# Value operands of 128 columns in a two-layer hybrid decoder trunk

### What is the reference?

```python
# even layer: compressed, selected and window branches, gated and summed (8 heads, 2 groups of K and V)
o_s = jnp.einsum('bgrtk,bgtkd->btgrd', p_s, v_sel)
o_w = jnp.einsum('bgrts,bsgd->btgrd', p_w, v_win)
o = g[..., 0:1] * o_c + g[..., 1:2] * o_s + g[..., 2:3] * o_w
# even layer: indexer-selected attention (8 heads share one K and one V)
o = jnp.einsum('bhtk,btkd->bthd', p, v_sel)
# odd layer: latent attention (8 heads, each with its own K and V)
o = jnp.einsum('bhts,bshd->bthd', p, v)
```

### What was edited?

In the even layer each value operand gets 128 columns: the 64 of its group or head in the half where its output belongs, and zeros in the other half. So two heads add into all 128 partitions of the bank, and the second one closes the sum; the indexer's heads are taken in pairs, both heads of a pair in turn for each query tile. The zeros are set once by VectorE, and ScalarE copies the value rows in halves. In the latent attention the operand is the value columns of both heads of a pair; each head gets a PSUM bank of its own, of which only the 64 partitions of the head are kept, so that there are eight evictions of 64 partitions on each engine instead of four of 128.

```diff
-    even += [("dsa", h, i) for h in range(B_HEADS) for i in range(NT)]
+    even += [("dsa", h + e, i) for h in range(0, B_HEADS, 2) for i in range(NT) for e in range(2)]
...
+    v_pad = [[ev_v[:, 0, :, :], view_rows(step[0])], [ev_v[:, 1, :, :], view_rows(step[1])],
+             [ev_v[:, 2, :, :], view_rows(sq[1])]]
...
-                     v=[ev_v[:, b, j, DH * g:DH * g + DH] for j in range(i + 1)],
-                     out=(h % 4, slice(DH * g, DH * g + DH), q), opens=False, closes=b > 0,
+                     v=[v_pad[b][g][:, j, :] for j in range(i + 1)],
+                     out=(h % 4, slice(0, P), q), opens=False, closes=n == 3,
...
-                     v=[ev_v[:, 2, j, 0:DH] for j in range(i + 1)], parts=[(0, w, ev_strip[g % 4][:, off:off + w], None)],
-                     out=(4 + h // 2, slice(e, e + DH), q), mask=taken_mask[:, i - 1, 0:w] if i else None)
+                     v=[v_pad[2][h % 2][:, j, :] for j in range(i + 1)],
+                     parts=[(0, w, ev_strip[g % 4][:, off:off + w], None)], opens=h % 2 == 0, closes=h % 2 == 1,
+                     out=(4 + h // 2, slice(0, P), q), mask=taken_mask[:, i - 1, 0:w] if i else None)
...
-                     v=[mla_v[:, j, DH * h:DH * h + DH] for j in range(i + 1)],
-                     parts=[(0, w, od_causal[:, off:off + w], None)], strip=None)
+                     v=[mla_v[:, j, P * (h // 2):P * (h // 2) + P] for j in range(i + 1)],
+                     parts=[(0, w, od_causal[:, off:off + w], None)], strip=None, out=(h, slice(0, P), q))
...
+    def out_rows(phase, f):
+
+        if JOBS[phase][0][0] != "mla":
+            return slice(0, P), f
+        return slice(DV // 2 * (f % 2), DV // 2 * (f % 2) + DV // 2), f // 2
...
+            def copy_half(key, k, dst, frm, to):
+
+                n = TURN[key] + k
+                act.wait_ge(turned, n + 1)
+                src = bank[B_T[n % 2]][:].rearrange("p (i t) -> p i t", i=NT)[:, :, frm:frm + DH]
+                return act.activation(dst[:, :, to:to + DH], src, ACT.Copy)
...
-                        act.activation(h_hi[:, f, :], src, ACT.Copy).then_inc(hi_done, 1)
+                        rows, chunk = out_rows(phase, f)
+                        act.activation(h_hi[rows, chunk, :], src[rows, :], ACT.Copy).then_inc(hi_done, 1)
...
+                copy_half("vg", 0, v_pad[2][1], 0, DH)
                 copy_rows("vg", 0, ev_v[:, 2, :, :], NT)
...
-                copy_rows("ev_v", 0, ev_v[:, 0, :, :], NT)
-                copy_rows("ev_v", 1, ev_v[:, 1, :, :], NT)
+                act.wait_ge(pad_zero, 5)
+                for b in range(2):
+                    copy_half("ev_v", b, v_pad[b][0], 0, 0)
+                    copy_half("ev_v", b, v_pad[b][1], DH, DH).then_inc(rows_done, 1)
...
+                for tile, at_ in ((v_pad[0][0], DH), (v_pad[0][1], 0), (v_pad[1][0], DH), (v_pad[1][1], 0), (v_pad[2][1], 0)):
+                    dve.memset(tile[:, :, at_:at_ + DH], 0.0).then_inc(pad_zero, 1)
...
                 dve.wait_ge(idx_added, (NT - 1) * IDX_HEADS)
+                dve.memset(v_pad[2][0][:, :, DH:P], 0.0).then_inc(pad_zero, 1)
```

More of the change, by code:

```diff
@@ L133, in put, with view_rows @@
             return t
+    def view_rows(t):
+        return t[:].rearrange("p (i d) -> p i d", i=NT)
     keep = Region(base)
@@ L337, in build @@
     cmp_done = sem("cmp_done")
+    pad_zero = sem("pad_zero")
     gate_exp = sem("gate_exp")
@@ L392, in build @@
     for name, k in [("pre0", 8), ("pre1", 16), ("ev_o", 8), ("mem0", 8), ("pre2", 8), ("xo0", 4), ("pre3", 16),
-                    ("pre4", 16), ("pre5", 16), ("cq", 2), ("ckv", 1), ("od_o", 4), ("mem1", 8), ("pre6", 8),
+                    ("pre4", 16), ("pre5", 16), ("cq", 2), ("ckv", 1), ("od_o", C_HEADS), ("mem1", 8), ("pre6", 8),
                     ("xo1", 4), ("pre7", 16)]:
@@ L416, in kind_of @@
         off = T - P - P * i
-        e = DH * (h % 2)
-        s = dict(blocks=i + 1, rows=P, w=w, mask=None, k_lo=None, scale=-DH ** -0.5,
-                 out=(h // 2, slice(e, e + DH), q))
+        s = dict(blocks=i + 1, rows=P, w=w, mask=None, k_lo=None, scale=-DH ** -0.5)
         s.update(opens=True, closes=True, turns=True)
@@ L1068, in even_mixer @@
                 pe.wait_ge(k_lo_pool, 2)
+                pe.wait_ge(pad_zero, 6)
                 attention(0)
@@ L1182, in odd_mixer @@
                 attention(3, {SUB_AT * (h + 1): lambda h=h: turn_sub(h) for h in range(D_HEADS)})
-                pe.wait_ge(lo_done, SPLIT["od_o"] + 4)
+                pe.wait_ge(lo_done, SPLIT["od_o"] + C_HEADS)
                 pe.wait_ge(sub_lo, D_HEADS)
@@ L1364, in output_leaves @@
                     act.wait_ge(pv_done, infos[s]["turn"] + 1)
-                    src = bank[B_O[f % 2]][:]
+                    src = bank[B_O[f % 2]]
                     if phase == 2:
-                        act.activation(diff_o[:, f, :], src, ACT.Copy).then_inc(diff_out, 1)
-                        act.activation(diff_sq[:, f, :], src, ACT.Square).then_inc(sub_sq, 1)
-                    else:
-                        act.activation(h_hi[:, f, :], src, ACT.Copy).then_inc(hi_done, 1)
+                        act.activation(diff_o[:, f, :], src[:], ACT.Copy).then_inc(diff_out, 1)
+                        act.activation(diff_sq[:, f, :], src[:], ACT.Square).then_inc(sub_sq, 1)
+                    else:
+                        rows, chunk = out_rows(phase, f)
+                        act.activation(h_hi[rows, chunk, :], src[rows, :], ACT.Copy).then_inc(hi_done, 1)
                 for s in range(len(infos) + OUT_AT + 1):
@@ L1382, in memory @@
             def memory(n, split_key):
-                act.wait_ge(lo_done, SPLIT[split_key] + (KC if n == 0 else 4))
+                act.wait_ge(lo_done, SPLIT[split_key] + KC)
                 act.dma_start(mem_sb[:], a["mem"]).then_inc(aux_in, 16)
@@ L1809, in low @@
                     f = infos[s]["out"][0]
+                    rows, chunk = out_rows(phase, f)
                     dve.wait_ge(hi_done, SPLIT[OUT_KEY[phase]] + f + 1)
-                    dve.tensor_tensor(h_lo[:, f, :], bank[B_O[f % 2]][:], h_hi[:, f, :].bitcast(F32),
+                    dve.tensor_tensor(h_lo[rows, chunk, :], bank[B_O[f % 2]][rows, :], h_hi[rows, chunk, :].bitcast(F32),
                                       ALU.subtract).then_inc(lo_done, 1)
```

### Where does the old version spend its time?

The page is one execution under the profiler, slowest core; times in us unless marked ns, Lnnn a source line. Parts: engine busy times, 40 slices in busy tenths (PEclk is TensorE's granted clock), DMA queues, the critical chain, the costliest instruction groups (busy, mean ns, idle before and its releaser), DMA issues.

```text
span 2400.3 us, 32890 instructions
## 1 busy us (share of the span) xinstructions
PE 2298.9 (96%) x11598; PEld 1896.6 (79%) x11598; DVE 1233.0 (51%) x2367; ACT 541.6 (23%) x1306; POOL 1359.6 (57%) x843
## 2 busy tenths in 40 slices
PE   6999999999999899999999999999889989999997
PEld 5888888676768788888888888888666878888886
DVE  5545314767767556553246545124465755645323
ACT  2110003216751441110021000012345244111000
POOL 5666665461137547666657666667330754766662
PEclk9999999898999999999999999999989999999998
DMA  5433332310023213333323333323210321333331
GB/s 195 159 97 96 94 94 65 110 62 16 21 71 106 71 36 114 96 96 90 97 86 97 96 96 91 91 90 102 66 36 31 106 71 36 114 96 96 90 97 51
DMA packets 62145, 205.60 MB, mean 86 GB/s; under 512 B 6815, under 2 KB 9247, under 8 KB 61652
## 3 DMA queue, kind: packets, MB, share of 16 engines
q1 hardware_dynamic: 55312, 187.86, 25.6%
q10 hardware_dynamic: 6724, 16.29, 2.0%
HBM read 201.98 MB, written 8.70 MB: 88 GB/s over the span
## 4 chain that ended last, share of the span: by engine, by line
PE 89%; DVE 6%; ACT 2%; issue 1%; POOL 1%; DMA 0%; SPq 0%; ACTq 0%; POOLq 0%; DVEq 0%
PE bank L727 25%; PE bank L729 25%; PE bank L728 25%; PE bank L996 5%; PE bank L979 2%; PE bank L965 2%; PE bank L962 1%; DVE h_lo L1589 1%; POOL sq_sum L621 1%; PE bank L1046 1%; PE bank L755 1%; PE bank L963 1%; DVE bank L1650 1%; PE bank L779 1%; DVE x_res L1658 0%
## 5 line engine op out<-in xcount | busy, mean ns | idle before, releaser
L597 POOL TENSOR_TENSOR w_lo<-w_raw,w_hi 128x1024 fp32r<-128x1024 f32 (+1 forms) x358 | 867.0, 2422 | 29.9
L727 PE MATMUL bank<-h_hi,w_hi 128*128 128x512 f32 (+1 forms) x2136 | 803.2, 376 | 29.0 <-DVE h_lo L1589 12.2
L728 PE MATMUL bank<-h_lo,w_hi 128*128 128x512 f32 (+1 forms) x2136 | 796.6, 373 | 0.0
L729 PE MATMUL bank<-h_hi,w_lo 128*128 128x512 f32 (+1 forms) x2136 | 796.3, 373 | 0.0
L595 POOL TENSOR_SCALAR w_hi<-w_raw 128x1024 fp32r<-128x1024 f32 (+1 forms) x358 | 383.0, 1070 | 728.9 <-PE bank L729 575.4
L727 PEld LDWEIGHTS bank<-h_hi,w_hi 128*128 128x128 f32 x2136 | 407.6, 191 | 106.6 <-issue 14.8
L729 PEld LDWEIGHTS bank<-h_hi,w_lo 128*128 128x128 f32 x2136 | 407.3, 191 | 69.4
L728 PEld LDWEIGHTS bank<-h_lo,w_hi 128*128 128x128 f32 x2136 | 407.9, 191 | 68.3
L729 PE MATMUL bank<-act_hi,w_lo 128*128 128x512 f32 (+1 forms) x792 | 295.2, 373 | 0.0
L728 PE MATMUL bank<-act_lo,w_hi 128*128 128x512 f32 (+1 forms) x792 | 292.4, 369 | 0.0
L727 PE MATMUL bank<-act_hi,w_hi 128*128 128x512 f32 (+1 forms) x792 | 291.9, 369 | 0.0
(11 more groups left out here) (253 smaller groups left out, 2417.3 us busy)
## 6 DMA issues: line engine op xcount, KB each, us to landing
w_raw<-in_w_up SPq DMA_DIRECT2D x176, 512.0 KB, 3.6
w_raw<-in_w_down SPq DMA_DIRECT2D x64, 448.0 KB, 3.3
w_raw<-in_w_down SPq DMA_DIRECT2D x32, 512.0 KB, 3.5
w_raw<-in_w_ev_in SPq DMA_DIRECT2D x19, 512.0 KB, 3.6
w_raw<-in_w_xkv SPq DMA_DIRECT2D x16, 512.0 KB, 3.5
w_raw<-in_w_od_in SPq DMA_DIRECT2D x16, 512.0 KB, 3.6
bias_line_rows<-bias_lines ACTq DMA_DIRECT2D x1, 6400.0 KB
ev_strip<-bias_line_rows ACTq DMA_DIRECT2D x16, 256.0 KB, 3.1
```

The lines of the kernel that those rows point to most:

```text
L597: pool.tensor_tensor(w_lo[j][:, 0:cols], raw[j][:, 0:cols], w_hi[j][:, 0:cols].bitcast(F32), ALU.subtract).then_inc(split_done, 1)
L727: pe.matmul(out, w_hi[j][:, w], hi, start=first, stop=False)
L728: pe.matmul(out, w_hi[j][:, w], lo, start=False, stop=False)
L729: return pe.matmul(out, w_lo[j][:, w], hi, start=False, stop=last)
```

### How long did it take before?

| what | value |
|---|---|
| time, median of 3 runs | 2396.91 us (2395.08 to 2403.14) |
| the profiled execution, its span | 2400.3 us |
| PE busy | 2298.9 us (96%) |
| DVE busy | 1233.0 us (51%) |
| ACT busy | 541.6 us (23%) |
| POOL busy | 1359.6 us (57%) |
| chain that ended last | PE 89%, DVE 6%, ACT 2% |
| of it, the value products (L996) | 5% |
| value products, 64 columns, even layer | x480, weight load 137 ns, matmul 273 ns (medians) |
| value products, 64 columns, latent | x160, weight load 137 ns, matmul 273 ns |
| value products, 128 columns, cross-attention | x128, weight load 192 ns, matmul 275 ns (minimum of the load 190 ns) |

### What was predicted before the run?

TensorE was taken to set the pace in both stretches (busy 166.0 of 168 us and 55.9 of 59 us). Removing 27 us there less 7 us of deductions gave 20 us, and with some shorter waits about 2375 us, range 2366 to 2385.

### Did it help?

The edit saved 1.3% of the run time.

The kernel takes 2369.89 us after the change (median of 4 runs, 2368.36 to 2370.87), against 2395.99 us before in the same measurement: 26.1 us less by the medians, a ratio of 0.989. The measurement's own ratio is lower, 0.987 with a 95% interval of 0.9853 to 0.9887, which is 31 us less (27 to 35). Runs of one kernel scatter by more than these differ (25 later runs of the kernel before lie at 2393 to 2397 us or at 2400 to 2405 us), so the saving is known only as some 26 to 31 us.

What follows compares the result with a forecast made beforehand.

Steps and rivals of the forecast that it cites:

- the price of a narrow group: Even and latent attention, TensorE: each group of narrow passes costs about 0.10 us on the way in, 0.11 us out.
- what VectorE would take back: Indexer's heads, even layer: VectorE, already busy for 127.2 of 168 us, becomes the limit in parts; 4 us taken off.
- The mechanism: Even and latent attention: 64-column value operands cost TensorE time entering and leaving each group and save none per pass.
- wider loads stay hidden: 640 wider weight loads (0.190 against 0.137 us) stay behind the pass before; otherwise 34 us more, about 2404 us.
- The 2 us taken off next to the compressed branch: Even attention: groups next to the compressed branch keep an operand of 64 rows or columns, so 2 us less is saved.
- some waits to become shorter: Some waits may shorten as well, place not named; no size of its own beside the 20 us sum.
- The 1 us for copies and zeroing: Ahead of the attention: the added copies and zeroing cost 1 us, taken off the saving.
- The latent evictions: Latent attention: four extra evictions per engine fall into idle time, VectorE being busy for 39.9 of 59 us; no cost.
- the saving on TensorE: 96 groups in the even layer and 32 in the latent attention, 0.21 us each: 20 us and 7 us, together 27 us.
- the deductions: Taken off the 27 us: 2 us by the compressed branch, 4 us for VectorE, 1 us for copies and zeroing; 7 us.

### Where the prediction was right, and the terms in which it failed

The main cause: in these kernels TensorE lost about 0.3 us for every group of 64-column value products between loads of 128 columns, at the steps into the group and out of it, and the change takes these steps away from the even and the latent attention. With the 64-column operands put back (and, in the even layer, the opening and closing of sums that goes with them), the kernel was as slow as before (2401.94 us against 2402.16 us on the same chip, ratio 1.0005, interval 0.999 to 1.0019), and TensorE's busy time in these two stretches returned to 222.81 us from 184.75 us (222.77 us before the change).

The step of the prediction that failed is the size of two terms: the price of a narrow group (the passes of one head's value product for one query tile, 64 columns wide), put at 0.21 us where 0.30 us were measured, and what VectorE would take back, put at 4 us where TensorE's idle time grew by 11.0 us. The mechanism held.

- **The mechanism was right.** The forecast said that a narrow group costs time on the way in and on the way out, that a narrow pass is no shorter than a wide one, and that wider loads stay hidden. All three hold: eight wide passes take 0.89 us, 0.112 us each, and the wide load (192 ns) starts 0.11 us ahead of its matmul while the pass before still runs. With widths that alternate inside a group, the eight passes took 1.45 us instead of 0.89 us, although half of them stayed wide: the loss goes with the steps between widths. It is not one of every load of 64 columns, as the transposes of the compressed branch show (last section). The Trainium skill ("TensorE: Matmul & The Clock Gate", in Part 3, "The mechanism") says that a weight load is pulled ahead of running matmuls when it goes to other rows of the array or to a background weight buffer, and a few lines on that it overlaps them only when the rows differ. The second statement doesn't fit this trace, since the wide loads go to the same 128 rows as the passes that they run under; the first can hold, though no run here shows the buffer.
- **The price per group was sized too low: 0.21 us forecast, 0.30 us measured** (TensorE's busy time fell by 38.0 us in 128 groups, of which up to some 3 us can be the clock's, as TensorE ran at half its clock for 17.1 us of the even attention before and 10.2 us after; from step to step the latent passes give about 0.32 us: 0.09 ahead of the group, 0.05 in its first pass, 0.09 behind it and 0.10 in the first logit pass, less 0.003 for each pass between). The forecast measured the way out up to the start of the logits that follow. In the latent attention the loss goes on inside them: the same two logit passes of 384 tokens took 0.91 us behind a narrow group and 0.81 us behind a wide one. In the even attention, where 96 of the 128 groups lie, it sits ahead of them: the logits of the query heads started 0.20 us behind the last narrow pass and start 0.03 us behind the last wide one (medians), where the forecast took 0.11 us for a wide pass. The missing term is about 0.10 us a group either way. The row of the latent logits stood among those read, but no wide counterpart was put beside it, and no row of the even attention was read at all.
- **The 2 us taken off next to the compressed branch were not lost.** Where 15 narrow groups followed the 64-column transposes of that branch, the step from the last transpose to the first value pass fell from a median of 0.201 to 0.110 us, as elsewhere. What kept its 0.20 us is the branch's own product with 64 rows, which the change leaves alone.
- **VectorE's share was too small: 4 us forecast, about 11 us measured.** TensorE's idle time in the two stretches grew from 8.0 to 19.0 us. In the even attention the transposes now wait 7.1 us for the scaled probabilities of the indexer's heads (0.8 us before). With VectorE scaling only one column of each tile, this wait was 2.1 us, and the distance between narrow and wide operands in the two stretches grew from 29.1 to 35.7 us, close to the 38.0 us that TensorE shed. The scaling explains about half: with full work TensorE was idle for 9.0 us more with wide operands than with narrow ones (19.0 against 10.0 us), with light work still for 4.5 us more (9.4 against 4.9 us), behind VectorE's other work. The forecast also counted on some waits to become shorter, without a row for it; they became longer.
- **The 1 us for copies and zeroing doesn't show.** The first logits of the even attention start at 537.61 us before and 538.57 us after, but kernels with the same copies and zeroing and other operands or lighter scaling had them at 536.90 to 538.43 us. Nothing can be read from 1 us there.
- **The latent evictions were nearly free, as said.** TensorE shed 8.4 us there and the stretch became 7.3 us shorter, with eight evictions per engine instead of four.

The forecast saving of 22 us (2375 from 2396.91 us) was too small by 4 to 9 us, as 26 us were measured by the medians and 31 us by the ratio. By the medians (2369.89 us) the time lies inside the range of 2366 to 2385 us; by the ratio of 0.987, which makes 2365.8 us of 2396.91, just below it. That it came so close is partly luck, as two errors offset one another: the saving on TensorE was sized 11 us too low (27 against 38 us), and the deductions at 7 us, where TensorE's waits took 11.

### What carries over to other kernels?

Before one values a narrow weight operand, put the rows of a narrow group beside those of a wide one and read from the start of the instruction ahead to the end of the one behind: the idle time of the weight-load row and the first passes behind it belong to the price (here about 0.30 us a group of five passes on average). A 64-column operand between 128-column ones can be padded with zeros, or given its neighbour's columns and half of the result left unread, at 0.112 us a pass against 0.109. Then look for the engine that is next: here 38 us of TensorE's time in the two stretches became 27 us of their length, because VectorE's work, its scaling above all, came to be waited for.

### What did the runs show of the hardware?

Not every load of 64 columns lost time. The compressed branch's transposes (128*64 in these rows) lie among 128-column loads. Timeline of TensorE with such a transpose and the six value passes behind it, the kernel before and the kernel after:

```profile
594.96 0.27 PE L979 MATMUL bank<-ident,cmp_prob 128*64 128x128 f32 x1
595.16 0.87 PE L996 MATMUL bank<-ev_probT,ev_v_rows 128*64 128x128 f32 x6
595.96 0.43 PE L965 MATMUL bank<-k_cmp,ev_proj 128*128 128x64 f32 x2
...
586.43 0.27 PE L986 MATMUL bank<-ident,cmp_prob 128*64 128x128 f32 x1
586.54 0.83 PE L1003 MATMUL bank<-ev_probT,step 128*128 128x128 f32 x6
587.21 0.33 PE L972 MATMUL bank<-k_cmp,ev_proj 128*128 128x64 f32 x2
```

Before, the step from the transpose to the value product took 0.20 us although both have 64 columns; after, it takes 0.11 us although the columns change from 64 to 128. So the transpose counted like a wide load, and the 64-column product is what cost. The number of rows counts in part too: steps between 128-row products and the latent logits with 96 rows took 0.11 us, steps from the transposes to the compressed branch's product with 64 rows 0.20 us. Why one form costs and another doesn't stays open here.

In the indexer's heads, a scaling of whole key blocks on VectorE that began under a GpSimd instruction ended 0.07 to 0.28 us behind it (all eleven in the kernel after). Timelines of the kernel after, first VectorE's (a 128x128 scaling while GpSimd stands idle, the same under GpSimd, and a 128x256 one under GpSimd):

```profile
651.74 0.29 DVE L1821 TENSOR_SCALAR ev_prob<-ev_prob,coef 128x128 f32<-128x128 f32 x1
...
667.31 2.01 DVE L1821 TENSOR_SCALAR ev_prob<-ev_prob,coef 128x128 f32<-128x128 f32 x1
...
670.97 1.87 DVE L1821 TENSOR_SCALAR ev_prob<-ev_prob,coef 128x256 f32<-128x256 f32 x1
```

and GpSimd's:

```profile
666.87 2.36 POOL L604 TENSOR_TENSOR w_lo<-w_raw,w_hi 128x1024 fp32r<-128x1024 f32 x1
...
670.33 2.37 POOL L604 TENSOR_TENSOR w_lo<-w_raw,w_hi 128x1024 fp32r<-128x1024 f32 x1
```

The scaling took 2.01 us instead of 0.29 us, and 667.31 + 2.01 = 669.32 us is within 0.1 us of the end of GpSimd's instruction (666.87 + 2.36 = 669.23); the other ends at 672.84, beside 672.70. Scalings of one column took 0.21 us with GpSimd busy or idle. GpSimd splits the next weights during the indexer's heads in the kernel before too, where scalings under it took up to 2.08 us; there TensorE was still busy for 54.59 of 56 us (656 to 712 us). That these long scalings are part of what gave back TensorE's saving fits the wait that fell to 2.1 us with one column, but no run moved GpSimd's work to show it alone. The Trainium skill ("SBUF — State Buffer", "SBUF: two separate sides") says that a VectorE instruction in a mode of two ports and a GpSimd instruction exclude one another for their full length. These rows agree as to the lengths; which mode the scaling ran in they don't show.

I had also not expected that changes of width inside a group of accumulating passes cost so much: three inside and one behind made eight passes 0.56 us longer (1.45 against 0.89 us).
